# Hybrid decoder layer on 8 cores: the order of a kernel's first block, of its norms and of its last state rows

### Which function is being tuned?

```python
h = _rmsnorm(x, norm_mix_g)
u = h @ w_in                       # columns: conf_val, conf_gate, q k v, z, beta, a
conf_out = swish(layernorm(causal_dwconv31(val * sigmoid(gate))))
qkv_c = silu(causal_dwconv4(qkv)); q, k = l2norm(q), l2norm(k)
o, S_new = _gated_delta_chunked(q, k, v, g, beta, S)   # triangular solve per chunk, state over chunks
o = _rmsnorm(o, dn_norm_g) * silu(z)
x = x + concat(conf_out, o) @ w_out
up = causal_dwconv3(_rmsnorm(x, norm_ffn_g) @ w_up)
x = x + (silu(gate) * val) @ w_down
x = x + (p @ w_ple) * sigmoid(x @ w_ple_gate)
y = _rmsnorm(x, norm_final_g)
```

### Which lines change?

The change reorders work and alters no arithmetic.

- SyncE loads the small tables in the order in which they are used. The conformer's sample history, the largest of the early loads, comes after the delta rule's constants. `const` keeps only the first table; the others become units `cols` of their own, and `qh` makes three groups of four transposes with one copy each. The load of `w_ple` moves from the start to `eg`.
- Block 0 projects only q, k and v ahead of the delta rule. `confhist`, the four `glu` and the eleven `uh` units go beside the delta rule, ahead of `cconv`; the weight groups of block 0 change order accordingly.
- The norms of block 1 beside block 0's delta rule get the weight 40 instead of 8.
- After `wout` of blocks 0 to 2 only two norms are begun; the others stand between the `glu` units of the next block.
- The last rows of the up projection of the last block (`histp`, kind 2) go out group by group during the up projection, with two stores each, instead of between the `down` units.

```diff
-        out += [("wi", b, g) for g in range(6)]
+        out += [("wi", b, g) for g in (range(6) if b else (2, 3, 4, 5, 0, 1))]
...
-    return {"z": 32, "cconv": 32, "ln": 48}.get(u[0], 4)
+    return {"z": 32, "glu": 64, "cconv": 32, "ln": 48}.get(u[0], 4)
...
-    if BLOCKS[b][1]:
-        yield ("confhist", b)
-    for k in range(4):
+    for k in range(4 if b else 0):
         yield ("glu", b, k)
...
-        if b == 0 and c < 11:
-            yield ("uh", 0, c)
+        if b == 0 and c in (1, 3, 5):
+            yield ("cols", {1: 1, 3: 3, 5: 4}[c])
+        if b == 0 and c == 6:
+            yield ("gfin",)
...
-    out = [("z", b, c) for c in range(4)] + [("cconv", b, k, g) for k in range(4) for g in range(4)] + [("ln", b, piece, 0) for piece in range(5)]
-    return [(mix_cols(u), [u]) for u in out] + [(8, us) for us in norm_units(b + 1)]
+    out = [("z", b, c) for c in range(4)] + [("confhist", b)] + [("glu", b, k) for k in range(4)] + [("uh", b, c) for c in range(11)] + [("cconv", b, k, g) for k in range(4) for g in range(4)] + [("ln", b, piece, 0) for piece in range(5)]
+    return [(mix_cols(u), [u]) for u in out] + [(40, us) for us in norm_units(b + 1)]
...
-                out.append((6 * nt, [("fconv", b, i - 1, q // 2)] + ([("hists", b, 2, i - 1)] if ns and q == 3 else [])))
+                out.append((6 * nt, [("fconv", b, i - 1, q // 2)] + ([("hists" if ns else "histp", b, 2, i - 1)] if (ns or b == LASTP) and q == 3 else [])))
...
-    if b == LASTP:
-        for g in range(11):
-            late.insert(2 + 2 * g, (4, [("histp", b, 2, g)]))
...
-            if t >= 2:
+            if b == LASTB and t >= 2:
                 yield ("normb", b, t - 2, "ffn")
-            yield ("normf", b, t, "ffn")
-        left = [("normb", b, t, "ffn") for t in range(max(nt - 2, 0), nt)]
+            if b == LASTB or t < 2:
+                yield ("normf", b, t, "ffn")
+        if b == LASTB:
+            left = [[("normb", b, t, "ffn")] for t in range(nt - 2, nt)]
+        else:
+            left = [[("normb", b, 0, "ffn"), ("normf", b, 2, "ffn")], [("normb", b, 1, "ffn"), ("normf", b, 3, "ffn")], [("normb", b, 2, "ffn")], [("normb", b, 3, "ffn")]]
...
                 sp.dma_start(out=xt[:, 0, :], in_=x_p[0:128, :]).then_inc(*landed("x_in0", 0))
+                load_stage(0)
                 for t in range(1, 4):
                     sp.dma_start(out=xt[:, t, :], in_=x_p[t * 128:(t + 1) * 128, :] if t < BLOCKS[0][0] else x_s).then_inc(*landed("xf_in%d" % t, 0))
-                sp.dma_start(out=st_conf_sb[0:120, :, :], in_=st_conf.rearrange("(r p) c -> p r c", p=120)).then_inc(*landed("st_conf_in", 0))
+                load_stage(2)
+                sp.dma_start(out=st_dn_sb[0:48, :], in_=st_dn).then_inc(*landed("st_dn_in", 0))
                 sp.dma_start(out=alog_bc[:], in_=a_log.to_broadcast([128, 4])).then_inc(*landed("alog", 0))
                 sp.dma_start(out=dtb_bc[:], in_=dt_b.to_broadcast([128, 4])).then_inc(*landed("dtb", 0))
-                sp.dma_start(out=st_dn_sb[0:48, :], in_=st_dn).then_inc(*landed("st_dn_in", 0))
+                for i in (1, 3, 4):
+                    load_stage(i)
+                sp.dma_start(out=st_conf_sb[0:120, :, :], in_=st_conf.rearrange("(r p) c -> p r c", p=120)).then_inc(*landed("st_conf_in", 0))
                 sp.dma_start(out=st_ffn_sb[0:32, :], in_=st_ffn).then_inc(*landed("st_ffn_in", 0))
```

More of the change, by code:

```diff
@@ L170, in ffn_units @@
             if i and q % 2:
-                out.append((6 * nt, [("fconv", b, i - 1, q // 2)] + ([("hists", b, 2, i - 1)] if ns and q == 3 else [])))
+                out.append((6 * nt, [("fconv", b, i - 1, q // 2)] + ([("hists" if ns else "histp", b, 2, i - 1)] if (ns or b == LASTP) and q == 3 else [])))
     for a in range(2):
-        out.append((6 * nt, [("fconv", b, 10, a)] + ([("hists", b, 2, 10)] if ns and a else [])))
+        out.append((6 * nt, [("fconv", b, 10, a)] + ([("hists" if ns else "histp", b, 2, 10)] if (ns or b == LASTP) and a else [])))
     late = []
@@ L209, in schedule @@
     yield ("normb", 0, sum(BLOCKS[0]) - 1, "mix")
+    yield ("cols", 2)
+    yield ("qh",)
     left = []
@@ L217, in schedule @@
             if left and u[0] in ("tail", "glu"):
-                yield left.pop(0)
+                for v in left.pop(0):
+                    yield v
         if b == LASTP:
@@ L583, in pe_program @@
             kind, b = u[0], (u[1] if len(u) > 1 else 0)
-            npt, ns, nt, L, NT = shape(b)
+            npt, ns, nt, L, NT = shape(b if kind != "cols" else 0)
             cf = cfs[b % 2]
@@ L587, in pe_program @@
                 pe.wait_ge(*done("ident", 0))
-                for i in range(5):
-                    o = take("cols", i)
-                    pe.wait_ge(*done("stage_in%d" % i, 0))
-                    pe.transpose(o[:, 0:CROWS[i]], stage[0:CROWS[i], i, :], ident_f[0:CROWS[i], 0:CROWS[i]]).then_inc(*fills("cols", i))
+            if kind in ("const", "cols"):
+                i = b
+                o = take("cols", i)
+                pe.wait_ge(*done("stage_in%d" % i, 0))
+                pe.transpose(o[:, 0:CROWS[i]], stage[0:CROWS[i], i, :], ident_f[0:CROWS[i], 0:CROWS[i]]).then_inc(*fills("cols", i))
+            elif kind == "qh":
                 for c3 in range(3):
+                    o = take("qh", c3)
+                    pe.wait_ge(*done("st_dn_in", 0))
                     for k in range(4):
-                        o = take("qh", c3, k)
-                        pe.wait_ge(*done("st_dn_in", 0))
-                        pe.transpose(o[:, 0:48], st_dn_sb[0:48, (c3 * 4 + k) * 128:(c3 * 4 + k + 1) * 128], ident_f[0:48, 0:48]).then_inc(*fills("qh", c3, k))
+                        ins = pe.transpose(o[:, k * 48:(k + 1) * 48], st_dn_sb[0:48, (c3 * 4 + k) * 128:(c3 * 4 + k + 1) * 128], ident_f[0:48, 0:48])
+                    ins.then_inc(*fills("qh", c3))
             elif kind == "uh":
@@ L1661, in pool_program @@
                 pool.dma_start(out=wtail[:], in_=w_in8.rearrange("p (k c) -> p k c", c=8)).then_inc(*landed("wtail", 0))
-                pool.dma_start(out=wple_sb[:], in_=w_ple.rearrange("p (k c) -> p k c", c=D)).then_inc(*landed("wple", 0))
                 asel(Ms[0][:], ones_f[:], [[-1, 128]], ALU.is_ge, -1, 1).then_inc(*sig("c_mask", 0))
@@ L1677, in pool_program @@
                 pool.wait_ge(*done("zero", "uhist"))
-                for i in range(5):
-                    pool.wait_ge(*drained("cols", i))
+            elif kind == "cols":
+                pool.wait_ge(*drained("cols", b))
             elif kind == "normf":
@@ L1760, in pool_program @@
             elif kind == "eg":
+                pool.dma_start(out=wple_sb[:], in_=w_ple.rearrange("p (k c) -> p k c", c=D)).then_inc(*landed("wple", 0))
                 for tt in range(4):
@@ L1840, in sp_program, with load_stage @@
             kind, b = u[0], (u[1] if len(u) > 1 else 0)
-            npt, ns, nt, L, NT = shape(b)
+            npt, ns, nt, L, NT = shape(b if kind != "cols" else 0)
             cf = cfs[b % 2]
             if kind == "const":
-                sp.dma_start(out=xt[:, 0, :], in_=x_p[0:128, :]).then_inc(*landed("x_in0", 0))
-                for i in range(5):
+                def load_stage(i):
                     r = 0
@@ L1906, in sp_program @@
                 rows = ((2, 32), (1, 4), (2, 4))[what]
-                sp.dma_start(out=dst[:, g * 512:(g + 1) * 512], in_=orow[rows[0]:rows[1], 0:512]).then_inc(*landed("orow_out", kind, what, g))
+                if what == 2:
+                    for half in range(2):
+                        sp.dma_start(out=dst[:, half * DFF + g * 256:half * DFF + (g + 1) * 256], in_=orow[2:4, half * 256:(half + 1) * 256]).then_inc(*landed("orow_out", kind, what, g))
+                else:
+                    sp.dma_start(out=dst[:, g * 512:(g + 1) * 512], in_=orow[rows[0]:rows[1], 0:512]).then_inc(*landed("orow_out", kind, what, g))
             elif kind == "hists":
```

36 lines of the change are left out of this document (18 added, 18 removed).

### Where does the old version spend its time?

The page is one execution under the profiler, slowest core; times in us unless marked ns, Lnnn a source line. Parts: engine busy times, 40 slices in busy tenths (PEclk is TensorE's granted clock), DMA queues, the critical chain, the costliest instruction groups (busy, mean ns, idle before and its releaser), DMA issues.

```text
span 1780.0 us, 31096 instructions; the slowest of 8 cores (1754.7 to 1780.0 us)
## 1 busy us (share of the span) xinstructions
PE 1442.7 (81%) x9370; PEld 810.1 (46%) x9525; DVE 774.6 (44%) x1392; ACT 594.4 (33%) x1100; POOL 599.5 (34%) x1041
## 2 busy tenths in 40 slices
PE   0886664599799888798999887998799988799986
PEld 0454444344456543344555443554455533455433
DVE  0434455431466644422466435312556625433225
ACT  0353232133444323134444312245444403233104
POOL 1244433156344410174554201453444401333100
PEclk9998886799899999899899988999899999899998
DMA  9440004561344365732454565521424456654342
GB/s 163 76 101 20 1 1 134 144 115 34 61 87 77 76 133 107 166 62 46 78 96 71 113 125 143 96 48 27 75 52 73 84 99 149 132 96 88 68 75 80
DMA packets 39679, 154.53 MB, mean 87 GB/s; under 512 B 4125, under 2 KB 16086, under 8 KB 26675
## 3 DMA queue, kind: packets, MB, share of 16 engines
q0 software_dynamic: 18288, 112.81, 36.2%
q1 hardware_dynamic: 21235, 39.72, 7.6%
HBM read 250.54 MB, written 15.49 MB: 149 GB/s over the span
## 4 chain that ended last, share of the span: by engine, by line
PE 62%; DVE 10%; issue 10%; DMA 8%; ACT 6%; POOL 3%; SPq 1%; DVEq 1%; ACTq 0%; POOLq 0%
PE pb L948 17%; PE pb L981 7%; PE pb L644 6%; PE pb L724 6%; PE pb L962 5%; DMA xt<-x_p 3%; PE pb L1007 2%; PE pb L656 2%; PE pb L629 2%; PE pb L633 2%; DMA alog_bc<-a_log 2%; PE pb L819 1%; PE pb L838 1%; DVE Em L1439 1%; DMA uniC<-x_p 1%
## 5 line engine op out<-in xcount | busy, mean ns | idle before, releaser
L948 PE MATMUL pb<-hTf,wr 128*128 128x512 bf16 x1348 | 333.9, 390 | 7.9 <-DVE rowf L1575 2.4
L948 PEld LDWEIGHTS pb<-hTf,wr 128*128 128x128 bf16 x1408 | 135.0, 100 | 145.2 <-issue 20.3
L981 PE MATMUL pb<-wr,uniA 128*128 128x512 bf16 x687 | 163.8, 393 | 14.6 <-issue 6.1
L724 PE MATMUL pb<-cbp,dgc 128*128 128x512 bf16 (+2 forms) x610 | 130.2, 350 | 18.3 <-POOL dgc L1737 16.7
L1814 POOL TENSOR_TENSOR dgf<-ident_b,fwT 128x384 bf16<-128x384 bf16 x176 | 142.0, 830 | 0.0
L1737 POOL TENSOR_TENSOR dgc<-ident_b,cwT 128x1024 bf16<-128x1024 bf16 x64 | 118.7, 1861 | 38.5 <-PE pb L726 21.9
L644 PE MATMUL pb<-hTa,wr 128*128 128x512 bf16 x489 | 123.6, 395 | 6.3 <-DVE A_bf L1450 2.5
L1623 POOL TENSOR_TENSOR small<-small,mhalf 128x1 f32<-128x1 f32 x51 | 28.3, 555 | 283.6 <-DVE small L1307 201.9
L981 PEld LDWEIGHTS pb<-wr,uniA 128*128 128x128 bf16 x704 | 70.1, 101 | 96.6 <-issue 25.2
L611 PE MATMUL pb<-ident_b,hb 128*128 128x128 bf16 x408 | 40.0, 259 | 77.4 <-DVE hb L1310 65.9
L1240 ACT ACTIVATE sig<-pb,colsT 128x512 f32<-128x512 f32 x110 | 68.3, 622 | 94.6 <-PE pb L962 74.0
(11 more groups left out here) (355 smaller groups left out, 2658.2 us busy)
## 6 DMA issues: line engine op xcount, KB each, us to landing
wr<-w_up POOLq DMA_DIRECT2D x44, 1024.0 KB, 8.9
wr<-w_in POOLq DMA_DIRECT2D x24, 1024.0 KB, 9.8
wr<-w_down POOLq DMA_DIRECT2D x16, 1024.0 KB, 9.1
xt<-x_p SPq DMA_DIRECT2D x17, 512.0 KB, 9.6
wr<-w_out POOLq DMA_DIRECT2D x8, 1024.0 KB, 8.9
wr<-w_pg POOLq DMA_DIRECT2D x8, 1024.0 KB, 9.3
y_p<-xt SPq DMA_DIRECT2D x15, 512.0 KB, 3.2
uniC<-x_p SPq DMA_DIRECT2D x13, 512.0 KB, 6.7
```

The costliest lines, as they stand in the source:

```text
L724: ins = insp = pe.matmul(o[:, 0:n], lhsT=dgc[g % 2][:, jj, :], rhs=cbp[:, k, c0 + j:c0 + j + n], start=j == 0, stop=j == CK - 1)
L948: ins = pe.matmul(o[:, 0:c1 - c0], lhsT=wbuf(("wu", b, i))[:, kc, q * 128:(q + 1) * 128], rhs=htf(c0, c1)[:, kc, :], start=kc == 0, stop=k ...
L981: ins = pe.matmul(bank("down", b, h, t), lhsT=act_rows(t * 128, t * 128 + 128)[:, k0 + kk, :], rhs=wbuf(("wd", b, h, g))[:, kk, :], start= ...
```

### How long did it take before?

| | |
|---|---|
| time, 3 runs | 1777.5, 1779.14, 1780.16 us; median 1779.14 |
| the profiled execution | 1781.03 us |
| its span, slowest core | 1780.0 us |
| spans of the 8 cores | 1754.7 to 1780.0 us |
| PE busy | 1442.7 us, 81% |
| VectorE, ScalarE, GpSimd busy | 44%, 33%, 34% |
| mean granted TensorE clock | 0.921 to 0.934 |

### What happened to the run time?

The kernel now needs 3.2% less time.

The changed kernel takes 1721.2 us (1722.61 and 1719.85) against 1779.45 before, measured on the same chip: ratio **0.9675, interval 0.9651 to 0.9698**. The prediction was 1719.

A forecast was written before the change was run, and what follows sets the result against it. Block 0 was taken as not bound by matmuls, with TensorE idling on loads and chains. Terms: 1781.0 - 44 (block 0) - 8 (block ends) - 8.5 (last block) = 1720.5, with the runs' median 1.9 lower: 1719 us, range 1698 to 1744.

The forecast's parts named there:

- The start: Start to first q/k/v projection: x_s lands at 27 us, projection at 33 (bounds 30 and 40) instead of 79; -46 us.
- The q/k/v stage: Block 0 projections: eleven uh units leave (4.0 us), three cols transposes come in; -3.5 us.
- The delta stage: Block 0 delta rule: 21.2 us more TensorE work, mostly hidden in idle time; +3 us, 139 us long, ending at 216.
- Its -12: Delta stage, second tile: reordering convolution units removes TensorE's waits for dgc (7.6 us) and A_bf (5.6 us); -12 us.
- 18 - 3: Delta stage: moved units delay the chain by 18 us; LayerNorm matmuls over tile 3's norm chain give back 3.
- The new wait: Ahead of block 0's sample states: state loads queue behind xa, about 15 us instead of 6; +9 us.
- The rest of block 0: First state product to block 1's glu: inserted norms add 2 us, earlier xin and glu give -9; glu at about 314.
- Ends of blocks 1 and 2: Behind wout: no norm wait, TensorE reaches glu about 4.5 us earlier at each end; -8 us (bounds 0 and -14).
- The last block: histp units moved into the up projection: TensorE's wait at row stores goes; -8.5 us (bounds 0 and -9).

The follow-up runs named there:

- x_first: Changed kernel with the second weight load issued only after ScalarE has squared the last x tile; 1720.6 us, ratio 0.9672 to the kernel before.
- conv_apart: Changed kernel with no block 0 convolution unit standing directly behind an onorm unit; 1724.7 us, ratio 0.9683 to the kernel before.
- conf_in_projections: Changed kernel with block 0's confhist, glu and uh units back in the projection stage, new start load order kept; 1741.8 us, ratio 0.9788 to the kernel before.
- all_four: rows_spread plus x tiles ahead of the second weight load and no convolution unit directly behind onorm; 1715.2 us, ratio 0.9638 to the kernel before.
- norms_behind: Changed kernel with first state loads ahead of x tiles, xa and block 1 norms behind the first state product; 1714.6 us, ratio 0.9623.
- rows_early: Changed kernel with block 0's four hists units moved in one heap into the delta stage, behind uh; 1738.4 us, ratio 0.9745 to the kernel before.
- rows_spread: norms_behind with block 0's four hists units in the delta stage, one per tile, at most one norm per state-stage step; 1718.2 us, ratio 0.9647.

### Where the prediction was right and where it was not, step by step

**The start** was right in its mechanism and 6 us too generous in the sum. `x_s` landed at 27.5, as said (27). The sum was made on a core that began its projections at 78.95; the median core began at 74.4, so 4.6 of the 6 us are that core's. The rest is the way from `x_s`, 7.9 us instead of 6. `w_ple`, which no longer loads here, is 512 KB by its DMA row, not the 2 MB of the prediction. That x waits its turn behind weight packets is shown by x_first: with one weight load fewer in flight the first projection starts 5.5 us earlier. The Trainium skill (DMA: Bandwidth & Descriptors, Queues, rings and completion order) says that a DMA engine takes turns between its queues packet by packet. The traces agree: before and in the changed kernel SyncE's queue got 148 and 132 packets beside 190 and 173 of the weights, nearly the same turns, and moved 0.06 and 0.27 MB in them.

**The q/k/v stage**: -1.8 for -3.5, within what cores differ.

**The delta stage** is the step that failed in size: +10.2 for +3, so that it ended at 226.4 us (median) and not at 216. Its -12 counted both long waits of the earlier trace rows as gone, since no convolution unit would wait behind `onorm`. In the changed kernel's delta stage (82 to 228 us) the same two releasers read:

```profile
PE pb L732 <- POOL dgc L1741: 6.8, 2, 5.8
...
PE pb L814 <- DVE A_bf L1455: 3.5, 2, 2.2
```

The longest of each fell from 7.6 and 5.6 us to 5.8 and 2.2, that is by 5 instead of 12, and these 7 us are nearly the whole miss. The wait of 5.8 stands at the next channel group, as conv_apart's GpSimd rows show. The rest of the sum came out: TensorE's busy time grew by 20.8 us and its idle time shrank by 10.6, 5 of them in the two waits, so the moved work cost 15 us, where the sum has 18 - 3. The clock does not explain the miss. The stage ran 37.2 us at half level where it was 25.6, but conf_in_projections, without the moved work, had some 36 at half level as well, and its stage took 137.3 us (136.8 before) with a busy time 1.3 above that of the kernel before. ScalarE got four table loads more in block 0 (19 for 15), not two, 1.28 us each, with the activation directly behind.

**The new wait** was there with its releaser and nearly its length: 14 us from `uw` to the state product on the slowest core for 15, and 6.9 more than before for 9. What the prediction missed is that there are two waits, one behind the other: the queue of loads, and the order of ScalarE and VectorE. Removing the first alone gave 2.5 us, removing both 7.9.

**The rest of block 0**: -8.3 for -7; `xin` took 5.3 us instead of 9.6, but was issued 29 us behind the last state product. `glu` of block 1 came at 321.1 (median; 325.4 on the slowest core) instead of the 314 that was stated.

**Ends of blocks 1 and 2**: -8 was forecast; from `wout` to the next q/k/v the two ends changed by +0.8 and -2.8 us, and undoing the edit cost nothing at either. The 5.4 us of the earlier trace rows had no norm to wait for in `wout`, but the norms' halves came up again between the `glu` units.

**The last block**: no wait of the rows was left, as stated, but the term was mis-sized: 14 for 8.5. It counted the idle time of the earlier trace rows and left out the clock behind it and the other gaps.

So the total was met partly by luck: the start, the delta stage and the block ends were each 6 to 7 us too hopeful, and two gains that were not in the sum made up for them, 6 us in the last block and 10 in block 1.

**Block 1** has the same order of instructions in both kernels from its first q/k/v projection on, but not the same PSUM banks. They go round in rotation, and `qh` now takes three of them instead of twelve, so the units behind it that share the rotation fall on other banks. Before, the second sum of block 1's LayerNorm (L754) and `decay` of its first tile both get bank 4, so `decay` waits until VectorE has read that sum (L1423). The next `z` unit (L644) gets bank 6, as `kq` did, and waits until VectorE has read that (L1450). Who TensorE waited for from `decay` on, before (451 to 634 us) and in the changed kernel (415 to 591 us):

```profile
PE pb L806 <- DVE A_bf L1450: 6.2, 2, 5.4
PE pb L819 <- ACT Rm L1183: 5.5, 1, 5.5
PE pb L766 <- DVE sig L1423: 2.7, 1, 2.7
PE pb L644 <- DVE A_bf L1450: 2.5, 1, 2.5
```

```profile
PE pb L814 <- DVE A_bf L1455: 6.2, 2, 5.3
PE pb L827 <- ACT Rm L1189: 5.8, 1, 5.8
PE pb L956 <- DVE rowf L1580: 2.3, 3, 1.0
```

There the LayerNorm's sum is in bank 0 and that `z` unit in bank 2, and both waits are gone, on all eight cores. The length of block 1 from q/k/v to `uw` goes by this bank:

| bank of the LayerNorm's second sum | kernels | q/k/v to `uw`, us |
|---|---|---|
| 4, as `decay` | before, all_four | 261.0, 261.1 |
| 0 | changed, norms_behind, and all others | 249.8 to 252 |
| 1 | conf_in_projections | 254.3 |
| 2 | rows_early, rows_spread | 255.0, 255.2 |

The waits of 2.7 and 2.1 to 3.0 us are back on every core of all_four. They are 5 of the 11 us between the first two lines of the table. Most of the rest is busy time, with 22.2 us at half level before, 25.6 in all_four and 11.9 in the changed kernel. That the clock fell because of these waits is likely but not tested, and no run moved the banks alone. But kernels with unlike blocks 0 and the same banks agree here. So it is most likely the banks, and not the length of block 0, that took back the gains of rows_spread and all_four: against norms_behind, all_four loses 10 us in block 1, rows_spread 5 in block 1 and 6 in block 3.

### What carries over to other kernels?

Where engines run in a written order, look behind a wait for the next instruction in the same order before pricing its removal: here the queue's wait and the engines' order had to go together (2.5 us against 7.9). A copy that waits for a store costs its idle time and then the clock behind it (some 4 us each in the stage of `down`), and if it stands on a chain the whole chain; give the row buffer a second half or put the copies a store's time apart. Where PSUM banks go round in rotation, an edit that takes a different number of them moves every later unit to another bank: compare the later stages too, by their waits and over all cores, before a gain or a loss there is put down to the edit. A stage that ends earlier is not yet a kernel that ends earlier.

### What was not expected of the hardware?

Waits for row stores cost TensorE about as much busy time as idle time: in the stage of `down` it had 24.7 us at half level with the rows in it, 13.3 with two row buffers, and 12.6 without the rows, for the same large matmuls. In block 1, from the first q/k/v projection to `uw`, two waits of 5 us together went with 11 us of length: 261.1 us in all_four, 249.8 in the changed kernel. Among norms_behind, rows_spread and all_four, `glu` of block 1 starts at 313.3, 308.2 and 300.2 us, and the median core ends at 1706.3, 1706.8 and 1708.3.
